# The second feed-forward matrix in one 512-column and one 256-column product instead of three of 256, in a two-block network kernel

## The chip, the cores and the metric

The kernel runs on one core of one Trainium2 chip. The metric is the device time of one execution in microseconds (us). The kernel before takes 2519.51 us, the median of three runs (2519.44 to 2521.61).

## The reference, cut to what matters

The network has a first block (a mixer and a mixture of experts), which the change does not touch, and then two layers of a second block. Each of the two layers ends in a feed-forward part on 256 positions of 1024 features:

```
for l in range(2):
    ...
    x = x + merged @ w_out[l]
    h2 = rms_norm(x, norm2_g[l])
    x = x + jnp.square(jax.nn.relu(h2 @ w_ff1[l])) @ w_ff2[l]
return x
```

`w_ff1` is 1024 x 4096, `w_ff2` is 4096 x 1024, all in float32. The change is in the product with `w_ff2`, twice per execution.

## The kernel before, in words

Features lie on the 128 partitions and the 256 positions (`T`) along the free axis, so an activation of 4096 features is 32 tiles of 128 x 256. A float32 product is made of products in the one-pass format float32r: each operand is split into a high part and a low part (value minus high part), and high x high, low weight x high operand and high weight x low operand are added into the same bank of PSUM. A bank holds 128 x 512 float32 numbers, of which these products use the first 256 columns. `halved_product` (lines 1798 to 1809) issues for each of 8 tiles of the contraction (`kt`) the three products of L1806 (high, high), L1807 (low weight, high operand) and L1808 (high weight, low operand). Each is a weight load of 128 x 128 and a product over 256 columns.

The feed-forward part of a layer walks through 18 blocks of weights of 2 MB (`j` from 0 to 17; 0 and 1 are the output matrix, 2 to 9 the first feed-forward matrix, 10 to 17 the second). For the second matrix, blocks 10 to 13 are the four contraction blocks (`kb`) of the first half of the outputs, and 14 to 17 those of the second half. In each block four banks (`i`), each for 128 output features, get 8 x 3 products, and after the last block of a half (`kb == 3`, j = 13 and 17) each bank is complete.

What sets the order around it:

- SyncE loads block j into one of two raw buffers (L1539), which is free when block j - 2 has been split.
- ScalarE copies the raw block into the high part (`ff_high`, L1877, two pieces of 128 x 2048). There are two pairs of high and low buffers, so it waits for the products of block j - 2.
- VectorE subtracts to get the low part (`ff_low`, L1884, two pieces).
- TensorE waits for the low part of block j, then issues its 96 products.
- VectorE adds each complete bank to the residual `k.h` (L2448, semaphore `h_out`), four times in j = 13 and four times in j = 17.
- In layer 0, ScalarE then makes from the new `h` the next layer's scaled input `gh` (L2105) and its square (L195), and TensorE adds up the squares with a matrix of ones (L202, `square_sum`), one such product behind each bank from the third on, for the square made two banks earlier. The next layer's first products (L1560) take `gh` tile by tile. In layer 1, TensorE transposes `h` (L172), and the result is copied and stored.

The split activation lies in one float32r array `k.act` of 80 tiles: the high part of tile m at 24 + m, the low part at 56 + m for m under 24 and at m - 24 for the last eight. ScalarE and VectorE write them during the blocks of the first matrix.

Of the kernel before, what the change touches and what calls it, by code (L numbers as in the profile page):

```python
# [11 lines left out]
ALU = mybir.AluOpType  # L12
# [4 lines left out]
T = 256  # L17
# [288 lines left out]
class Mix:  # L306


    def __init__(self, k):
        self.n1, self.uc, self.xa, self.z, self.g = k.tiles(0, 8), k.tiles(8, 8), k.tiles(16, 24), k.tiles(40, 16), k.tiles(56, 16)  # L310
        self.ut = k.flat(72, 8 * 286).rearrange("p (b n) -> p b n", b=8)
        self.xt = k.flat(81, 3 * 259).rearrange("p (b n) -> p b n", b=3)
        self.sg = k.tiles(52, 4)
        self.g1 = k.gain[:, 0:8]
        self.mr = k.scratch(17, 256)
        sm = k.tiles(89, 4)
        self.cs, self.dt, self.ex = sm[:, 0, :], sm[:, 1, :], sm[:, 2, :]
        self.cs_parts, self.pick_head = k.parts[:, 3, 768:1024], k.parts[:, 3, 1024:1056]
        self.rest = sm[0:32, 3, 0:128]
        self.ea = k.misc[:, 1:2]  # L320
        self.col = k.misc[:, 32:192]
        self.gt = [k.scratch(0, 768)[:, 384 * i:384 * i + 384] for i in range(2)]
        self.lb = [k.scratch(3, 1536)[:, 384 * i:384 * i + 384] for i in range(4)] + [k.scratch(21, 768)[:, 384 * i:384 * i + 384] for i in range(2)]
        self.xdt = [k.scratch(9 + 4 * i, 1024).rearrange("p (t h c) -> p t h c", t=2, h=8) for i in range(2)]
        self.ucl, self.uch, self.zl, self.zh = k.act[:, 8:16, :], k.act[:, 72:80, :], k.act[:, 40:56, :], k.act[:, 24:40, :]
        self.yc, self.tmp = k.tiles(16, 8), k.tiles(82, 2)
        self.ycl, self.ych = k.act[:, 16:24, :], k.act[:, 0:8, :]


def halves(k, j, shape):  # L330
# [1071 lines left out]
class Layer:  # L1402


    def __init__(self, k, l):
        self.n, self.gh = k.tiles(0, 8), k.tiles(8, 8)
        self.norm = k.tiles(91, 1)[:, 0, :]
        self.oa, self.ob, self.oc = k.tiles(8, 4), k.tiles(12, 4), k.tiles(16, 4)
        self.cq, self.ckv, self.gq, self.gk, self.gr, self.su = (k.tiles(at, n) for at, n in ((20, 3), (23, 2), (25, 2), (27, 2), (29, 4), (33, 4)))
        self.gv = k.flat(37, 1024).rearrange("p (t n) -> p t n", t=2)  # L1410
        self.gate = k.tiles(41, 24)
        self.kpe = k.misc[:, 192:256].rearrange("p (t n) -> p t n", t=2)
        self.lr = k.tiles(89, 1)[:, 0, :]

        self.qt = k.scratch(0, 2048).rearrange("p (h n) -> p h n", h=8)
        self.kt = k.scratch(8, 2048).rearrange("p (h n) -> p h n", h=8)
        self.qm = k.scratch(16, 768).rearrange("p (h n) -> p h n", h=8)
        self.km = k.scratch(19, 768).rearrange("p (h n) -> p h n", h=8)
        self.pt = [k.scratch(24 + 2 * i, 512).rearrange("p (s n) -> p s n", s=4) for i in range(2)]
        self.v = k.flat(65, 1024).rearrange("p (t h n) -> p t h n", t=2, h=8)  # L1420
        self.sc = [k.scratch(16 + 4 * i, 1024).rearrange("p (h n) -> p h n", h=4) for i in range(2)]
        self.sq = k.scratch(22, 768).rearrange("p (h n) -> p h n", h=8)
        self.sm = k.tiles(90, 1)[:, 0, :]
        self.rope = k.tiles(91, 2)

        self.bc = k.scratch(28, 512).rearrange("p (t n) -> p t n", t=2)
        self.x = k.scratch(30, 512).rearrange("p (t n) -> p t n", t=2)
        self.eb, self.enb, self.ke, self.gqt, self.gkt, self.ket = (k.scratch(2 * i, 512).rearrange("p (t n) -> p t n", t=2) for i in range(6))
        self.st = k.scratch(14, 768).rearrange("p (i n c) -> p i n c", i=2, n=3)
        self.at = k.scratch(17, 512).rearrange("p (b n) -> p b n", b=2)  # L1430
        self.gsq, self.groot, self.ginv = (k.scratch(at, 1024).rearrange("p (h n) -> p h n", h=4) for at in (20, 24, 0))

        self.bt = [k.flat(57 + 2 * i, 512).rearrange("p (t n) -> p t n", t=4) for i in range(2)]
        self.ct = [k.flat(61 + 2 * i, 512).rearrange("p (s n) -> p s n", s=16) for i in range(2)]
        buf = [k.flat(69 + 2 * i, 512).rearrange("p (q n) -> p q n", q=2) for i in range(8)]
        self.sn, self.cs, (self.pr, self.pi, self.sx, self.sy) = buf[0:2], buf[2:4], buf[4:8]
        self.sg = k.tiles(69, 4)
        self.lsq, self.lroot, self.linv = k.scratch(0, 1280).rearrange("p (t n) -> p t n", t=5), k.scratch(5, 256), k.scratch(6, 256)
        f = k.flat(83, 512)
        names = ("lr", "st", "a", "b", "kr", "r", "th", "dn", "e", "s1", "sh", "re", "im", "m2", "cr", "ci", "u", "w")  # L1440
        self.p = {n: f[:, 16 * i:16 * i + 16] for i, n in enumerate(names)}
        self.p["mag"], self.p["ph"] = k.misc[:, 32:48], k.misc[:, 48:64]

        self.mg, self.tmp, self.mgl, self.mgh = k.tiles(20, 8), k.tiles(28, 2), k.act[:, 60:68, :], k.act[:, 68:76, :]
        self.nh, self.nl = k.act[:, 8:16, :], k.act[:, 16:24, :]
        self.high = [k.act[:, 24 + m, :] for m in range(32)]
        self.low = [k.act[:, (56 + m if m < 24 else m - 24), :] for m in range(32)]
        self.relu, self.hsq = k.tiles(80, 2), k.tiles(82, 2)


# [91 lines left out]
def layer_pe(k, e, l, emptied_by):  # L1542
    v = Layer(k, l)
    n = v.n
# [267 lines left out]
    for j in range(10):  # L1812
        e.wait_ge(*k.at("ff_low", 2 * (NSPLIT * l + j + 1)))
        for i in range(4):
            m = 4 * j + i
# [12 lines left out]
    for half in range(2):  # L1828
        bs = [wide.take(("ff2", 8 * l + 4 * half + i)) for i in range(4)]
        for kb in range(4):  # L1830
            j = 10 + 4 * half + kb
            e.wait_ge(*k.at("ff_low", 2 * (NSPLIT * l + j + 1)))
            e.wait_ge(*k.at("hid_low", 32 * l + 8 * kb + 8))
            for i in range(4):
                halved_product(bs[i], j, i, lambda kt: (v.low[8 * kb + kt], v.high[8 * kb + kt]), kb == 0, kb == 3)
                if kb == 3:
                    m = 4 * half + i
                    wide.until(bs[i], *k.at("h_out", 8 * l + m + 1))
                    if l == 0 and m >= 2:
                        square_sum(k, e, SQ["in1"] + m - 2, ROOT["in1"], m == 2, False)  # L1840
    if l:
        for n in range(4):
            b = wide.take(("out", n))
# [276 lines left out]
def layer_ve(k, e, o, l):  # L2120
# [292 lines left out]
    for j in range(NSPLIT):  # L2413
        if j == 0:
            ff_low(k, o, l, 1)
        elif j == 2:
            inv = inverse(k, o, ROOT[f"mid{l}"])
            o.after()
            for m in range(8):
                o.done(e.scalar_tensor_tensor(v.n[:, m, :], k.h[:, m, :], k.par(f"n2g{l}")[:, m:m + 1], inv, ALU.mult, ALU.mult), k.s("n_mid"))  # L2420
            for m in range(8):
                e.wait_ge(*k.at("n_high", 8 * l + m + 1))
                o.done(e.tensor_tensor(v.nl[:, m, :], v.n[:, m, :], v.nh[:, m, :].bitcast(F32), ALU.subtract), k.s("n_low"))  # L2423
            ff_low(k, o, l, 3)
        elif j < NSPLIT - 1:
            ff_low(k, o, l, j + 1)
        if l == 0 and j == 11:
            for part in range(5):
                space_steps_ve(k, e, o, 1, part)
        for i in range(4):  # L2430
            m = 4 * j + i
            if j < 2:
                e.wait_ge(*k.at("mm_ff", 72 * l + m + 1))
                o.done(e.tensor_tensor(k.h[:, m, :], k.pb[k.bank["ff", 72 * l + m]][:, 0:T], k.h[:, m, :], ALU.add), k.s("h_mid"))
            elif j < 10:
                m -= 8
                if m:
                    low_done[(m - 1) % 2] = hid_low(m - 1)
                e.wait_ge(*k.at("relu", 32 * l + m + 1))
                if m >= 2:  # L2440
                    o.after(low_done[m % 2])
                o.done(e.tensor_tensor(v.hsq[:, m % 2, :], v.relu[:, m % 2, :], v.relu[:, m % 2, :], ALU.mult), k.s("hid_sq"))
                if m == 31:
                    hid_low(31)
            elif j in (13, 17):
                m = 4 * (j // 17) + i
                e.wait_ge(*k.at("mm_ff", 72 * l + (56 if j == 13 else 72) - 3 + i))
                o.done(e.tensor_tensor(k.h[:, m, :], k.pb[k.bank["ff2", 8 * l + m]][:, 0:T], k.h[:, m, :], ALU.add), k.s("h_out"))  # L2448
    if l:
        for n in range(4):  # L2450
            if n % 2:
# [149 lines left out]
```

## Time and profile before

| | |
|---|---|
| median of three runs | 2519.51 us (2519.44 to 2521.61) |
| the profiled execution: its own time | 2519.78 us |
| the profiled execution: its span, first to last instruction | 2518.0 us |
| TensorE busy, share of the span | 2116.3 us, 84% |
| VectorE busy | 1004.6 us, 40% |
| ScalarE busy | 670.1 us, 27% |
| mean granted TensorE clock | 0.92 of 2.4 GHz |

Busy time of TensorE counts a matmul from its start to its modelled end, and matmuls overlap. So the time that a product costs in a stream is read from the distance of two starts, not from the duration of one. Weight loads are recorded on a row of their own (PEld), and a plain float32 matmul appears as two records with two passes over its columns each. A granted clock of 1.00 is 2.4 GHz, and one of 0.50 is 1.2 GHz.

### The profile page before, as it was taken

How to read it: one execution, taken by the hardware profiler on the slowest of the kernel's cores; microseconds unless marked ns; L12 is line 12 of the kernel's file. 1: busy time of each engine (PE TensorE's matmuls, PEld its weight loads, DVE VectorE, ACT ScalarE, POOL GpSimd, SP SyncE). 2: the span in 40 equal slices, each digit the busy share in tenths (PEclk: the TensorE clock that was granted, in tenths of full speed). 3: DMA queues.
4: the chain of work that ended last, by engine and by line, in shares of the span. 5: the costliest groups of instructions: out<-in, count | busy, mean ns of one | idle time of the engine just before them, and what ended most of it. 6: DMA issues, size and time to landing. Idle time of an engine off the chain costs nothing.

```text
span 2518.0 us, 32134 instructions
## 1 busy us (share of the span) xinstructions
PE 2116.3 (84%) x13155; PEld 1574.6 (63%) x13155; DVE 1004.6 (40%) x2031; ACT 670.1 (27%) x1121; POOL 27.6 (1%) x47
## 2 busy tenths in 40 slices
PE   6999999766766666776666799979999999889999
PEld 4888789533333333333333466769899857678999
DVE  1577856310001111100000346863665348745653
ACT  2127854200000000000000123622554216523542
POOL 0000000000000000000000200000000200000000
PEclk8999999798888788888888899989999999999999
DMA  8435654899999999999999823314355425123452
GB/s 319 150 136 180 228 168 151 366 419 420 419 419 420 420 419 419 420 420 420 419 420 419 287 92 103 116 62 168 139 182 187 113 77 184 68 100 134 168 195 91
DMA packets 174502, 631.87 MB, mean 251 GB/s; under 512 B 9792, under 2 KB 28768, under 8 KB 125200
## 3 DMA queue, kind: packets, MB, share of 16 engines
q1 hardware_dynamic: 173008, 628.48, 64.2%
q0 software_dynamic: 1344, 1.28, 0.3%
q8 instruction: 107, 1.75, 0.3%
q14 instruction: 43, 0.35, 0.0%
HBM read 628.69 MB, written 1.05 MB: 250 GB/s over the span
## 4 chain that ended last, share of the span: by engine, by line
PE 58%; DMA 18%; SPq 10%; DVE 9%; ACT 3%; issue 2%; DVEq 0%; ACTq 0%
PE pb L177 25%; DMA ring<-in_w 12%; SPq L972 9%; PE pb L1806 6%; PE pb L1807 6%; PE pb L1808 6%; DMA ar<-in_w 5%; PE pb L1059 4%; PE pb L1085 2%; PE pb L497 1%; PE pb L496 1%; PE pb L498 1%; DVE ar L2338 1%; PE pb L202 1%; PE pb L1032 1%
## 5 line engine op out<-in xcount | busy, mean ns | idle before, releaser
L177 PE MATMUL pb<-ar,ring 128*128 128x256 f32 (+1 forms) x2864 | 660.4, 390 | 43.4 <-ACT ar L1969 16.0
L177 PEld LDWEIGHTS pb<-ar,ring 128*128 128x128 f32 (+1 forms) x2864 | 551.5, 195 | 139.7 <-issue 35.8
L1806 PE MATMUL pb<-act,parts 128*128 128x256 f32 x1152 | 331.9, 288 | 12.1 <-DVE act L2423 12.1
L1807 PE MATMUL pb<-act,parts 128*128 128x256 f32 x1152 | 328.3, 285 | 0.0
L1808 PE MATMUL pb<-act,parts 128*128 128x256 f32 x1152 | 328.1, 285 | 0.0
L1059 PE MATMUL pb<-ring,ar 128*32 128x512 f32 x1448 | 245.5, 689 | 90.1 <-DMA ring<-in_w 66.3
L1806 PEld LDWEIGHTS pb<-act,parts 128*128 128x128 f32 x1152 | 222.2, 193 | 13.3 <-issue 12.9
L1807 PEld LDWEIGHTS pb<-act,parts 128*128 128x128 f32 x1152 | 222.3, 193 | 0.5
L1808 PEld LDWEIGHTS pb<-act,parts 128*128 128x128 f32 x1152 | 222.2, 193 | 0.0
L1085 PE MATMUL pb<-ring,ar 128*32 128x512 f32 x704 | 152.8, 847 | 76.1 <-DMA ring<-in_w 55.9
L1884 DVE TENSOR_TENSOR parts<-ring,parts 128x2048 fp32r<-128x2048 f32 x72 | 161.8, 2288 | 111.3 <-ACT parts L1877 111.3
L1059 PEld LDWEIGHTS pb<-ring,ar 128*32 128x32 f32 x1448 | 63.7, 124 | 213.5 <-issue 212.8
L1286 DVE TENSOR_TENSOR ar<-ar,pb 128x512 f32<-128x512 f32 x16 | 11.0, 687 | 424.8 <-PE pb L1059 424.8
L1139 ACT ACTIVATE ar<-pb 128x512 f32<-128x512 f32 x16 | 9.6, 597 | 587.8 <-PE pb L1085 587.8
L1059 PE MATMUL pb<-ar 128*32 128x512 f32 x600 | 131.1, 696 | 36.3 <-DMA ring<-in_w 22.5
L177 PE MATMUL pb<-ar 128*128 128x128 f32 x512 | 126.5, 424 | 41.9 <-DVE ar L1263 39.6
L177 PEld LDWEIGHTS pb<-ar 128*128 128x128 f32 x512 | 123.5, 335 | 56.2 <-DVE ar L1263 53.9
L1877 ACT ACTIVATE parts<-ring 128x2048 fp32r<-128x2048 f32 x72 | 133.5, 1901 | 79.0 <-PE pb L1808 76.3
L1085 PEld LDWEIGHTS pb<-ring,ar 128*32 128x32 f32 x704 | 37.6, 147 | 154.9 <-issue 154.0
L1294 DVE COPY ar<-pb 128x512 f32<-128x512 f32 x16 | 11.1, 692 | 274.3 <-PE pb L1085 274.3
L1085 PE MATMUL pb<-ar 128*32 128x512 f32 x320 | 86.8, 820 | 35.7 <-DMA ring<-in_w 21.1
L730 DVE SCALAR_TENSOR_TENSOR ar<-ar,par 128x256 f32<-128x256 f32 x240 | 104.7, 477 | 0.0
(377 smaller groups left out, 2463.6 us busy)
## 6 DMA issues: line engine op xcount, KB each, us to landing
ring<-in_w SPq DMA_DIRECT2D x269, 1024.0 KB, 26.9
ar<-in_w SPq DMA_DIRECT2D x115, 1024.0 KB, 26.9
ring<-in_w_in SPq DMA_DIRECT2D x36, 2048.0 KB, 7.9
ring<-in_w_ff SPq DMA_DIRECT2D x32, 2048.0 KB, 8.8
ring<-in_w_ada SPq DMA_DIRECT2D x12, 2048.0 KB, 12.7
ring<-in_w_ssm_out SPq DMA_DIRECT2D x4, 2048.0 KB, 8.8
ring<-in_w_out SPq DMA_DIRECT2D x4, 2048.0 KB, 7.9
ring<-in_w_cv_out SPq DMA_DIRECT2D x2, 2048.0 KB, 7.9
```

The lines of the kernel that those rows point to most:

```text
L177: ins = e.matmul(out, l, r, start=(i == 0), stop=(i == len(pairs) - 1))
L202: e.matmul(k.pb[SUMS][:, 0:T], k.con("ones"), k.tiles(85 + g % 2, 1)[:, 0, :], start=first, stop=last).then_inc(k.s("squared_sum"), 1)
L496: e.matmul(k.pb[b][:, 0:T], wh[:, j, c0:c0 + 128], xh[:, j, :], start=(j == 0), stop=False)
L730: made[m] = o.done(e.scalar_tensor_tensor(uc[:, m, :], ut[:, m, j:j + T], cw[:, m, j:j + 1], uc[:, m, :], ALU.mult, ALU.add), k.s("taps") ...
L972: e.dma_start(half_slot(k, n, [128, kt, 2048 // kt]), src).then_inc(k.s(f"expert{n % HALVES}"), 16)
L1059: ins = e.matmul(k.pb[b][32 * j:32 * j + 32, :], v.xg[i][:, kt, 32 * j:32 * j + 32], w[j][:, m, :], start=(kt == 0), stop=(kt == 7))
L1085: ins = e.matmul(k.pb[yb[c]][32 * j:32 * j + 32, :], v.ht[i][:, kt, 32 * j:32 * j + 32], w[j][:, m, 512 * c:512 * c + 512], start=(kt == 0 ...
L1806: e.matmul(k.pb[b][:, 0:T], wh[:, kt, c0:c0 + 128], xh, start=(first and kt == 0), stop=False)
L1807: e.matmul(k.pb[b][:, 0:T], wl[:, kt, c0:c0 + 128], xh, start=False, stop=False)
L1808: ins = e.matmul(k.pb[b][:, 0:T], wh[:, kt, c0:c0 + 128], xl, start=False, stop=(last and kt == 7))
L1877: o.done(o.e.activation(high[:, 4 * i:4 * i + 4, :], raw[:, 4 * i:4 * i + 4, :], ACT.Copy), k.s("ff_high"))
L1884: o.done(o.e.tensor_tensor(low[:, 4 * i:4 * i + 4, :], raw[:, 4 * i:4 * i + 4, :], high[:, 4 * i:4 * i + 4, :].bitcast(F32), ALU.subtract) ...
```

## The change

In the blocks of the second matrix, the products of the high weights with the high and with the low operand become one product of 512 columns: its moving operand is a pattern of two runs of 256 columns in `k.act` (the tile that lies lower comes first), and its output is a whole bank. The product of the low weights with the high operand stays, and goes into the first 256 columns. So there are two weight loads and two products for each tile instead of three and three. The two halves of the bank are two partial sums of the same 128 x 256 outputs. VectorE adds first the one and then the other to `k.h`; the second addition waits for the first and signals `h_out`. The last tile of a half's last block issues the narrow product first and the wide one last. The output matrix and the first feed-forward matrix keep `halved_product`.

```
+def both_halves(k, low, high):
+    first, second = (low, high) if low < high else (high, low)
+    return k.act[:, first:second + 1:second - first, :]
+
+def wide_product(k, e, b, wl, wh, both, xh, first, last):
+    p = k.pb[b][:, :].rearrange("p (a n) -> p a n", a=2)
+    if not last:
+        e.matmul(p, wh, both, start=first, stop=False)
+        return e.matmul(k.pb[b][:, 0:T], wl, xh, start=False, stop=False)
+    e.matmul(k.pb[b][:, 0:T], wl, xh, start=False, stop=False)
+    return e.matmul(p, wh, both, start=False, stop=True)
...
+        self.both = [both_halves(k, 56 + m if m < 24 else m - 24, 24 + m) for m in range(32)]
...
+            wl, wh = halves(k, j, [8, 512])
             for i in range(4):
-                halved_product(bs[i], j, i, lambda kt: (v.low[8 * kb + kt], v.high[8 * kb + kt]), kb == 0, kb == 3)
+                for kt in range(8):
+                    m = 8 * kb + kt
+                    ins = wide_product(k, e, bs[i], wl[:, kt, 128 * i:128 * i + 128], wh[:, kt, 128 * i:128 * i + 128], v.both[m], v.high[m],
+                                       kb == 0 and kt == 0, kb == 3 and kt == 7)
+                ins.then_inc(k.s("mm_ff"), 1)
...
-                o.done(e.tensor_tensor(k.h[:, m, :], k.pb[k.bank["ff2", 8 * l + m]][:, 0:T], k.h[:, m, :], ALU.add), k.s("h_out"))
+                p = k.pb[k.bank["ff2", 8 * l + m]]
+                t = o.done(e.tensor_tensor(k.h[:, m, :], p[:, 0:T], k.h[:, m, :], ALU.add))
+                o.done(o.after(t).tensor_tensor(k.h[:, m, :], p[:, T:2 * T], k.h[:, m, :], ALU.add), k.s("h_out"))
```

How it stands on TensorE where the second matrix of layer 0 begins: first before, then with the change (L340 and L341 are the first two matmuls of `wide_product`, L1823 to L1825 the lines of `halved_product`, which moved down in the file):

```order
L1807 MATMUL pb<-act,parts 128x256
L1808 MATMUL pb<-act,parts 128x256
L1806 MATMUL pb<-act,parts 128x256
L1807 MATMUL pb<-act,parts 128x256
L1808 MATMUL pb<-act,parts 128x256
L1806 MATMUL pb<-act,parts 128x256
L1807 MATMUL pb<-act,parts 128x256
L1808 MATMUL pb<-act,parts 128x256
```

```order
L1824 MATMUL pb<-act,parts 128x256
L1825 MATMUL pb<-act,parts 128x256
L340 MATMUL pb<-act,parts 128x512
L341 MATMUL pb<-act,parts 128x256
L340 MATMUL pb<-act,parts 128x512
L341 MATMUL pb<-act,parts 128x256
L340 MATMUL pb<-act,parts 128x512
L341 MATMUL pb<-act,parts 128x256
```

Three rows of 256 columns for a tile have become one of 512 and one of 256, in the same place and behind the same waits; TensorE issues 512 matmuls fewer in all.

VectorE in the second matrix of layer 0, first before, then with the change (L1884 and L1906 are the subtraction of `ff_low`, L2448 and L2471 the addition of the bank's first 256 columns, L2472 that of its last 256):

```order
L1884 TENSOR_TENSOR parts<-ring,parts 128x2048 x4
L2448 TENSOR_TENSOR h<-pb,h 128x256 x4
L1884 TENSOR_TENSOR parts<-ring,parts 128x2048 x6
L2448 TENSOR_TENSOR h<-pb,h 128x256 x4
```

```order
L1906 TENSOR_TENSOR parts<-ring,parts 128x2048 x4
L2471 TENSOR_TENSOR h<-pb,h 128x256
L2472 TENSOR_TENSOR h<-pb,h 128x256
L2471 TENSOR_TENSOR h<-pb,h 128x256
L2472 TENSOR_TENSOR h<-pb,h 128x256
L2471 TENSOR_TENSOR h<-pb,h 128x256
L2472 TENSOR_TENSOR h<-pb,h 128x256
L2471 TENSOR_TENSOR h<-pb,h 128x256
L2472 TENSOR_TENSOR h<-pb,h 128x256
L1906 TENSOR_TENSOR parts<-ring,parts 128x2048 x6
```

Each of the 16 additions of the program has become two, one behind the other; nothing else on VectorE has moved.

## Rows read from the trace of the kernel before

**Rows 1.** The page: busy time of the engines, first of the three product lines.
```profile
PE 2116.3 (84%) x13155; PEld 1574.6 (63%) x13155; DVE 1004.6 (40%) x2031; ACT 670.1 (27%) x1121; POOL 27.6 (1%) x47
...
L1806 PE MATMUL pb<-act,parts 128*128 128x256 f32 x1152 | 331.9, 288 | 12.1 <-DVE act L2423 12.1
```

**Rows 2.** Windows, both second-matrix stages, one at the low clock: span, PE, PEld, DVE, ACT, POOL, clock, DMA share, GB/s.
```profile
1876.50:1970.80 94.30, 94.30 (x781) 94.03 (x780) 40.86 (x54) 37.15 (x39) 0.00 (x0) 1.00 0.47 167
2419.30:2511.40 92.10, 92.10 (x770) 92.08 (x768) 35.51 (x24) 26.72 (x16) 0.00 (x0) 1.00 0.36 129
...
1782.00:1787.00 5.00, 5.00 (x24) 5.00 (x25) 5.00 (x8) 3.34 (x2) 0.00 (x0) 0.50 0.00 0
```

**Rows 3.** Chain that ended last: next layer's first products, end of the program (start, us, what).
```profile
1971.37 3.45 PE pb L1560 x16
...
2511.46 0.13 PE pb L1808
2511.62 0.43 DVE h L2448
...
2512.19 1.95 PE pb L172 x16
```

**Rows 4.** Timeline around a bank's end in layer 0: start, duration, engine.
```profile
1960.88 0.59 PE L202 MATMUL pb<-ar,const 128*128 128x256 f32 x2
...
1961.12 0.47 PE L1806 MATMUL pb<-act,parts 128*128 128x256 f32 x1
1961.31 0.19 PEld L1807 LDWEIGHTS pb<-act,parts 128*128 128x128 f32 x1
1961.42 0.28 PE L1807 MATMUL pb<-act,parts 128*128 128x256 f32 x1
...
1961.66 0.28 PE L1806 MATMUL pb<-act,parts 128*128 128x256 f32 x1
1961.66 0.19 PEld L1807 LDWEIGHTS pb<-act,parts 128*128 128x128 f32 x1
...
1962.02 0.28 PE L1806 MATMUL pb<-act,parts 128*128 128x256 f32 x1
```

**Rows 5.** Timeline of TensorE, plain float32 streams elsewhere, each merged to one row.
```profile
1699.70 20.67 PE L177 MATMUL pb<-ar,ring 128*128 128x256 f32 x95
2049.82 5.74 PE L177 MATMUL pb<-ring,ar 128*128 128x512 f32 x13
1448.75 2.51 PE L177 MATMUL pb<-ring,ar 128*128 128x32 f32 x21
1564.78 0.94 PE L1616 MATMUL pb<-ring 96*128 96x128 f32 x7
```

**Rows 6.** Timeline of VectorE, layer 0: small dependent operations, splitting and additions.
```profile
1901.99 0.60 DVE L1904 TENSOR_TENSOR ar<-ar 128x16 f32<-128x16 f32 x3
...
1903.13 4.49 DVE L1884 TENSOR_TENSOR parts<-ring,parts 128x2048 fp32r<-128x2048 f32 x2
1913.36 4.49 DVE L1884 TENSOR_TENSOR parts<-ring,parts 128x2048 fp32r<-128x2048 f32 x2 [5.74 <-ACT parts L1877]
1917.77 0.75 DVE L2448 TENSOR_TENSOR h<-pb,h 128x256 f32<-128x256 f32 x2
...
1926.40 4.49 DVE L1884 TENSOR_TENSOR parts<-ring,parts 128x2048 fp32r<-128x2048 f32 x2 [2.76 <-ACT parts L1877]
```

**Rows 7.** Timeline of ScalarE, layer 0: the split in block 13, first square, last gh.
```profile
1911.34 3.72 ACT L1877 ACTIVATE parts<-ring 128x2048 fp32r<-128x2048 f32 x2 [7.80 <-PE pb L1808]
...
1918.64 0.40 ACT L195 ACTIVATE ar<-h 128x256 f32<-128x256 f32 x1
...
1971.43 0.51 ACT L2105 ACTIVATE ar<-h,par 128x256 f32<-128x256 f32 x1 [2.48 <-DVE h L2448]
```

**Rows 8.** Timeline of TensorE, block 13: the first square sum.
```profile
1919.71 0.59 PE L202 MATMUL pb<-ar,const 128*128 128x256 f32 x2
```

**Rows 9.** The page, DMA issues: KB each, us to landing.
```profile
ring<-in_w_ff SPq DMA_DIRECT2D x32, 2048.0 KB, 8.8
```

## The prediction, made before the changed kernel ran

> **What bounds the kernel now.** I read the page first. TensorE is busy for 84% of the span and VectorE for 40%, and L1806, the first of the three product lines, stands there with 1152 matmuls of 288 ns [rows 1]. Those durations overlap: they can't be added. The other two lines have as many. 1152 is 18 blocks x 4 banks x 8 tiles x 2 layers. The second matrix has 8 of the 18 blocks, so 512 of each line, 768 matmuls a layer.
>
> Then the windows over the two stages [rows 2]. In layer 1, 92.10 us hold 770 matmuls, two of them begun before: 768 steps of 120 ns. TensorE and its weight loads are busy for all of it, at a granted clock of 1.00, which is 2.4 GHz. VectorE is busy for 39% and ScalarE for 29%. Layer 0 is the same with six square sums between. The chain of waits ends in these products, one addition and the transposes [rows 3]. So the stage is bound by TensorE's stream of loads and products, and what a tile's two or three products cost in a row is what the change is worth.
>
> **What a step of 120 ns is made of.** Three products take 360 ns (1961.66 to 1962.02) [rows 4]. Two things run side by side in each step: the columns stream, and the next weights load. The same rows show their coupling. Each load is recorded as it starts with the stream of the product ahead of it (both 1961.66). The place behind the square sum shows which of the two waits for the other: L1806 is ready at 1961.12, but the next load starts only at 1961.31, when the two 216 ns records of L202 (from 1960.88) are through and L1806 can begin to stream; L1807 follows 0.11 us later. A load thus does not run ahead of the product before it: one set of weights waits at most.
>
> What each half costs alone, from plain float32, whose records make two passes over their columns [rows 5], the last record's own duration taken off:
> - 512 column passes (256 columns): (20.67 - 0.38) / 94 = 216 ns.
> - 1024 passes (512 columns): (5.74 - 0.59) / 12 = 429 ns. Half the difference of the two is 107 ns for 256 passes, and 2 to 3 ns stay over for each record. The load hides fully here.
> - 32 columns: (2.51 - 0.28) / 20 = 112 ns. The stream is far shorter, so this is the load.
> - 128 columns: (0.94 - 0.28) / 6 = 110 to 112 ns, with a stream of about 109 beside it.
>
> By these, 256 columns in one pass should stream in 109 ns and the load take 112, and the row shows 120: 8 to 11 ns more than either. At the low clock, 1.2 GHz (0.50 from 1782 to 1787), 24 products take 5.00 us [rows 2], so a step is about 0.21 us, which is 256 columns at that clock and nothing more. No row tells whether the 8 to 11 ns lie in the load (slowed while a one-pass stream reads 256 four-byte columns), in each product, or in each column. That is the whole uncertainty.
>
> **The change, part by part.**
> - *Wide product, 512 times.* Bounds: 216 ns below (512 passes of plain float32, load hidden [rows 5]); 240 above, if 512 columns cost twice 256 [rows 4]. I take 216: in every row in which the stream is longer than the load, the excess is 2 to 3 ns, and a wide stream is longer.
> - *Narrow product, 512 times.* The load of the next high weights starts with it and is longer than its stream, so it costs 112 (plain load [rows 5]) to 120 (same product now [rows 4]). I take 120, the same instruction.
> - *Sum:* 336 instead of 360 for each tile: 24 x 512 = 12.3 us less. The 512 removed loads and 512 removed products are in this. Where two wide or two narrow products meet (the last tile of a half) the sum is the same.
> - *Second addition, 16 times.* The first takes 0.43 us [rows 3]. Of three small dependent operations of 0.18 us, which take 0.60 together [rows 6], each starts 0.03 us behind the end of the one before, so 0.46 each. At the program's end the transposes wait for it: + 0.46 us. At layer 0's end the last `gh` starts at 1971.43 [rows 7] and is made by 1971.94, but the next products begin at 1971.37, run 3.45 us for 16 records [rows 3], and need the last tile for the last two, at about 1974.4: 2.4 us of cover, and 0.46 hides. In the other 14, VectorE has gaps (39% busy).
> - *A new wait in block 13 of layer 0.* TensorE's first square sum there starts at 1919.71 [rows 8]; the square is done at 1919.04 (1918.64 + 0.40 [rows 7]), 0.67 us earlier, since the addition had to wait for the split (to 1917.77 [rows 6]). The square comes 0.46 later and three banks of 8 tiles end 24 x 0.024 = 0.58 sooner: 0.37 us of waiting, + 0.4. Behind it on TensorE stand only the next bank's products. In block 17 nothing is split, and each square has two banks of time.
> - *Split and loads,* at nothing. The split made in block 13 starts with it (1911.34 [rows 7]) and ends 6.5 us later (1913.36 + 4.49 = 1917.85 [rows 6]); it must be ready when the block ends, 11.5 us now, 32 x 0.336 = 10.75 then. In block 14 it ends at 1930.9 [rows 6], 0.5 later with the additions, for a need at some 1923.3 + 10.75 = 1934.0: 2.6 us of cover. The low part for block 13 follows work for the next layer without a gap and ends at 1903.13 + 4.49 = 1907.6 [rows 6], for a need at 1911.1; that need comes three blocks sooner, 3 x 0.77 = 2.3 us, which leaves 1.2. A block of weights lands in 8.8 us [rows 9] and has a block and more. Where such cover goes, the price is how late the split is.
> - *Clock.* Granted 1.00 all through; the stretch before it is not touched. Later pauses shift by 6 us against the low-clock stretches; a step there costs some 90 ns more (0.21 us against 120), so I allow 1.5 us either way.
>
> Sum: - 12.3 + 0.46 + 0.4 = - 11.5 us on 2519.78, the profiled execution's own time (1.8 over its span): 2508.3. The median shown is 0.3 lower, so **2508.0**. A measurement of this kernel can tell 0.2% (5 us) from no change.
>
> The Trainium skill ("TensorE: Matmul & The Clock Gate", Back-to-back issue gap) puts a warm stream at N / 2.4 + 2.5 ns, 216 for 512 columns; the plain rows agree with it, and the one-pass row, 120 where it would have 109, does not. Under LDWEIGHTS it gives 128 / 1.2 = 107 ns for a load, never longer than its stream; by both figures a tile would cost 325 ns and the gain would be nearer 17 us. The measured 120 decides for me.
>
> **The rivals.**
> - *The excess belongs to each product.* Then wide is 120 + 107 = 227, a tile 347, and 13.3 x 512 = 6.8 us go; the wait in block 13 shrinks to 0.1: 2513.2. For it: the first product behind the square sum had its weights early and still took 0.11 to 0.12 [rows 4]. Against it: plain records show 2 to 3 ns.
> - *The narrow one falls to the plain load's 112,* since the excess comes from having three one-pass streams on end. A tile is 328, 16.4 us go, less 0.46 and 0.6: 2504.2.
> - *The excess belongs to each column.* Wide is 240, a tile 360, nothing is gained, and the additions stay: + 0.46, 2520.0. For it: 120.0 for 256 would be a reading rate of four-byte columns just under the clock. Against it: nothing of the kind in the plain rows, but those read each column for two passes, so they could not show it.
> - *Slower.* The one pass doesn't hold for 512 columns or for two runs, and the wide product makes two passes, as plain float32 of 512 columns does: 429 ns [rows 5], a tile 549, + 189 x 512 = 97 us: 2617. It decides from 240 ns on: above that each ns costs 0.51 us. Against it: the bank's 512 columns are one run in PSUM, and each run of the operand is as long as today's.
> - *The change does not do what it says:* excluded by the order, 512 columns stand there.
>
> **How the numbers follow.** My forecast 0.46; excess per product 0.23; narrow at 112 0.09; per column 0.16; two passes 0.03; other 0.03. The likeliest is 2508.0. The range takes in all up to the per-column case, for both bounds of the wide product's price: 2504.0 to 2520.5. Faster by over 5 us: 0.46 + 0.09 + three quarters of the 0.23 (its gain of 6.2 is near the line) = 0.72. Within: the rest of that, 0.16 and 0.01 = 0.23. Slower: 0.05.
>
> **What the profile after would show.** Steps: a load behind each product's start; wide to narrow 216, 227 or 240 ns apart, narrow to wide 112 or 120. Stage of layer 1: 256 x 0.336 = 86.0 us instead of 92.1 (88.7 or 92.2 for the rivals). A wait of some 0.4 us ahead of the first square sum in block 13. At the end, two additions 0.46 apart. I am wrong if the wide product is past 225 ns, or if ScalarE's copy or VectorE's subtraction ends a wait of TensorE in blocks 11 to 17.

## The result, and the profile after

The changed kernel takes 2516.48 us (median of 20 runs, 2513.44 to 2519.05). The kernel before, on the same chips, takes 2520.41 us (20 runs, 2517.52 to 2523.22). The ratio is 0.9984 with a 95% interval of 0.9978 to 0.999: 3.9 us or 0.16% less, inside the 0.2% that the prediction counts as no change. The forecast was 2508.0, 11.5 us less. The time lies in the range, which reached up to a case without any gain, but the gain is a third of the forecast.

The page of the profiled execution (its time 2516.38 us): span, engines, and the two matmuls of a tile in the new order.

```profile
span 2514.6 us, 31126 instructions
...
PE 2112.1 (84%) x12643; PEld 1546.3 (61%) x12643; DVE 1011.6 (40%) x2047; ACT 670.1 (27%) x1121; POOL 27.5 (1%) x47
...
L340 PE MATMUL pb<-act,parts 128*128 128x512 f32 x496 | 176.0, 399 | 0.0
...
L341 PE MATMUL pb<-act,parts 128*128 128x256 f32 x496 | 138.9, 280 | 0.0
```

The change does what it says: TensorE issues 512 matmuls and 512 loads less than in [rows 1], VectorE 16 operations more. The durations of the two product lines overlap, so what a product costs is read from starts. Here is the timeline of TensorE in layer 1 (start, duration, engine):

```profile
2450.03 0.40 PE L340 MATMUL pb<-act,parts 128*128 128x512 f32 x1
...
2450.27 0.28 PE L341 MATMUL pb<-act,parts 128*128 128x256 f32 x1
...
2450.27 0.19 PEld L340 LDWEIGHTS pb<-act,parts 128*128 128x128 f32 x1
...
2450.39 0.40 PE L340 MATMUL pb<-act,parts 128*128 128x512 f32 x1
2450.63 0.28 PE L341 MATMUL pb<-act,parts 128*128 128x256 f32 x1
2450.75 0.40 PE L340 MATMUL pb<-act,parts 128*128 128x512 f32 x1
2450.98 0.28 PE L341 MATMUL pb<-act,parts 128*128 128x256 f32 x1
2451.09 0.40 PE L340 MATMUL pb<-act,parts 128*128 128x512 f32 x1
```

Wide to narrow is 0.24, 0.24, 0.23, narrow to wide 0.12, 0.12, 0.11; three tiles take 1.06 us (2450.03 to 2451.09), 353 ns each, where three took 1.08 before. Over the stage the mean is 236 ns from wide to narrow and 117 from narrow to wide; over both layers it is 235 and 116.5. The narrow one is where the forecast put it (120); the wide one was to take 216. The windows over the two stages, to be held against [rows 2] (span, PE, PEld, DVE, ACT, POOL, clock, DMA share, GB/s):

```profile
1877.80:1970.10 92.30, 92.30 (x526) 80.27 (x525) 43.97 (x62) 37.19 (x39) 0.12 (x1) 1.00 0.49 171
2417.20:2507.30 90.10, 90.10 (x513) 78.23 (x512) 38.50 (x31) 26.74 (x16) 0.00 (x0) 1.00 0.38 132
...
1926.00:1958.00 32.00, 32.00 (x187) 27.99 (x186) 13.48 (x6) 10.53 (x6) 0.00 (x0) 1.00 0.50 174
```

In layer 1, 256 tiles take 90.1 us, with TensorE busy for all of it at a granted clock of 1.00, as before. Weight loads are no longer busy throughout: 78.2 us of 90.1, where it was 92.08 of 92.10. The third row lies in the second half of layer 0: 186 loads in 32.00 us are 93 tiles of 344 to 347 ns. There a tile costs less, with the same instructions, than in layer 1.

The end of the program, to be held against [rows 3]; first the last product's start, then the two additions and the transposes:

```profile
2507.31 0.39 PE L343 MATMUL pb<-act,parts 128*128 128x512 f32 x1
2507.74 0.42 DVE L2471 TENSOR_TENSOR h<-pb,h 128x256 f32<-128x256 f32 x1 [1.93 <-PE pb L343]
2508.20 0.42 DVE L2472 TENSOR_TENSOR h<-pb,h 128x256 f32<-128x256 f32 x1
...
2508.77 0.41 PE L172 MATMUL pb<-const,h 128*128 128x128 f32 x2 [1.07 <-DVE h L2472]
```

From the first addition to the transposes it is 1.03 us, where it was 0.57 (2511.62 to 2512.19): the + 0.46 of the forecast. In block 13 of layer 0, the first square sum, against [rows 8]; the first line is the load of that square sum before the change, the others are with it:

```profile
1919.60 0.31 PEld L202 LDWEIGHTS pb<-ar,const 128*128 128x128 f32 x2
...
1919.72 0.40 ACT L195 ACTIVATE ar<-h 128x256 f32<-128x256 f32 x1
...
1919.90 0.39 PE L343 MATMUL pb<-act,parts 128*128 128x512 f32 x1
...
1920.18 0.30 PEld L202 LDWEIGHTS pb<-ar,const 128*128 128x128 f32 x2 [0.20 <-ACT ar L195]
1920.18 0.70 PE L202 MATMUL pb<-ar,const 128*128 128x256 f32 x2
...
1920.95 0.28 PE L341 MATMUL pb<-act,parts 128*128 128x256 f32 x1
```

The square is done at 1920.12 (1919.72 + 0.40), and the load of the square sum waits for it, as the releaser in brackets says. From the start of the last product ahead of the square sum to the start of the second one behind it, it is 1.05 us (1919.90 to 1920.95); without the second addition (below) it is 0.90. The new wait is there, and costs 0.15 us instead of 0.4. At layer 0's end:

```profile
1969.76 0.59 PE L202 MATMUL pb<-ar,const 128*128 128x256 f32 x2
...
1970.18 1.67 PE L1577 MATMUL pb<-ar,ring 128*128 128x256 f32 x7
...
1970.41 0.42 DVE L2472 TENSOR_TENSOR h<-pb,h 128x256 f32<-128x256 f32 x1
1970.87 0.51 ACT L2127 ACTIVATE ar<-h,par 128x256 f32<-128x256 f32 x1 [2.44 <-DVE h L2472]
```

The next layer's products (L1577) begin at 1970.18, ahead of the last addition and the last `gh`, and no wait of TensorE stands there: the second addition is hidden. Between 1870 and 1971 us the trace lists no wait of TensorE for the split or its copy.

**Where the 3.4 us between the two spans lie.** The second matrix of layer 0, from its first product to the next layer's first, takes 92.40 us (1877.78 to 1970.18) for 94.69 before (1876.51 to 1971.20): - 2.3. The second matrix of layer 1 with its additions, to the transposes, takes 91.59 (2417.18 to 2508.77) for 92.93 (2419.26 to 2512.19): - 1.3. The work between them, 447.00 for 448.06, gives - 1.1, and what lies ahead of the changed place + 1.3. The sum is - 3.4. The last two are not the change's own work. So the change is worth 3.6 us, and repeated runs show 3.9 (above) and 4.2 (below).

### The profile page after: what moved, and what is told of

Same layout as the page of the kernel before. It is cut to its first block, busy times and chain, and to the rows that moved or that the text cites. A ratio compares the mean times of both kernels' runs of the same rounds, so it can differ in the third digit from the quotient of the medians.

```text
span 2514.6 us, 31126 instructions
## 1 busy us (share of the span) xinstructions
PE 2112.1 (84%) x12643; PEld 1546.3 (61%) x12643; DVE 1011.6 (40%) x2047; ACT 670.1 (27%) x1121; POOL 27.5 (1%) x47
## 3 DMA queue, kind: packets, MB, share of 16 engines
HBM read 628.69 MB, written 1.05 MB: 250 GB/s over the span
## 4 chain that ended last, share of the span: by engine, by line
PE 57%; DMA 18%; SPq 12%; DVE 8%; ACT 3%; issue 2%; DVEq 0%; ACTq 0%
PE pb L177 25%; DMA ring<-in_w 12%; SPq L988 11%; DMA ar<-in_w 5%; PE pb L340 5%; PE pb L1075 4%; PE pb L1823 3%; PE pb L1824 3%; PE pb L1825 3%; PE pb L341 2%; PE pb L1101 1%; PE pb L513 1%; PE pb L512 1%; PE pb L514 1%; PE pb L202 1%
## 5 line engine op out<-in xcount | busy, mean ns | idle before, releaser
L1906 DVE TENSOR_TENSOR parts<-ring,parts 128x2048 fp32r<-128x2048 f32 x72 | 161.8, 2289 | 107.8 <-ACT parts L1899 107.8
L1823 PE MATMUL pb<-act,parts 128*128 128x256 f32 x640 | 186.0, 291 | 12.1 <-DVE act L2445 12.1
L1824 PE MATMUL pb<-act,parts 128*128 128x256 f32 x640 | 183.4, 287 | 0.0
L1825 PE MATMUL pb<-act,parts 128*128 128x256 f32 x640 | 183.2, 286 | 0.0
L340 PE MATMUL pb<-act,parts 128*128 128x512 f32 x496 | 176.0, 399 | 0.0
L1075 PE MATMUL pb<-ar 128*32 128x512 f32 x600 | 133.7, 705 | 29.7 <-DMA ring<-in_w 18.4
L341 PE MATMUL pb<-act,parts 128*128 128x256 f32 x496 | 138.9, 280 | 0.0
L1823 PEld LDWEIGHTS pb<-act,parts 128*128 128x128 f32 x640 | 125.2, 196 | 13.2 <-issue 12.9
L1824 PEld LDWEIGHTS pb<-act,parts 128*128 128x128 f32 x640 | 125.3, 196 | 0.3
L1825 PEld LDWEIGHTS pb<-act,parts 128*128 128x128 f32 x640 | 125.2, 196 | 0.0
## 6 DMA issues: line engine op xcount, KB each, us to landing
ar<-in_w SPq DMA_DIRECT2D x115, 1024.0 KB, 26.8
```

The source lines that it names most:

```text
L340: e.matmul(p, wh, both, start=first, stop=False)
L341: return e.matmul(k.pb[b][:, 0:T], wl, xh, start=False, stop=False)
L1075: ins = e.matmul(k.pb[b][32 * j:32 * j + 32, :], v.xg[i][:, kt, 32 * j:32 * j + 32], w[j][:, m, :], start=(kt == 0), stop=(kt == 7))
L1823: e.matmul(k.pb[b][:, 0:T], wh[:, kt, c0:c0 + 128], xh, start=(first and kt == 0), stop=False)
L1824: e.matmul(k.pb[b][:, 0:T], wl[:, kt, c0:c0 + 128], xh, start=False, stop=False)
L1825: ins = e.matmul(k.pb[b][:, 0:T], wh[:, kt, c0:c0 + 128], xl, start=False, stop=(last and kt == 7))
```

## The experiments

The questions: why 235 and not 216, and were the small terms right? In these kernels lines move, so the wide and narrow products are told by their shapes, 128x512 and 128x256. "Tile" is one wide and one narrow product, and "stage" the second matrix of layer 1, from its first product to the last one. Where one run stands against one run, a microsecond or two between the whole times says nothing, and the distances of starts decide.

### One run of 512 columns

```
-  wide_product(..., v.both[m], v.high[m], ...)
+  wide_product(..., k.act[:, 24 + 8 * kb + min(kt, 6):26 + 8 * kb + min(kt, 6), :], v.high[m], ...)
```

> The wide product takes as its moving operand two neighbouring tiles of high parts, one run of 512 columns, instead of two runs of 256 far apart (so the products with the low operand are not the right ones; widths, loads and order are those of the change). If the jump between the two runs costs the 19 ns that the wide product has over 216, its step falls from 235 to about 216 ns and a tile from 353 to about 334. If the excess comes with the columns (four-byte columns in one pass stream slower than the clock) or from the weight load beside the stream, the step stays at 235 and the tile at 353.

The tile is 353 again (wide 235.8, narrow 117.3), the stage 90.14 us, the time 2518.49 (before: 2521.22). The jump between the two runs of the operand costs nothing.

### The narrow product left out

```
+  ins = e.matmul(p, wh[:, kt, 128 * i:128 * i + 128], v.both[m], start=kb == 0 and kt == 0, stop=kb == 3 and kt == 7)
```

> The narrow products with the low weights are left out; 256 wide products a layer follow each other, each with one weight load. If the excess belongs to the columns or to the load beside them, each step is 235 ns and the second-matrix stage of layer 1 has 256 x 0.235 = 60.2 us of products. If it comes from the change between wide and narrow, the steps fall towards 216 (55.3 us).

A window and the merged timeline row of wide products alone:

```profile
2425.00:2450.00 25.00, 24.60 (x109) 20.38 (x109) 16.47 (x15) 11.17 (x6) 0.00 (x0) 1.00 0.48 168
...
2436.63 3.56 PE L1856 MATMUL pb<-act,parts 128*128 128x512 f32 x15
```

15 products from 2436.63 take 3.56 us; less the last one's own 0.40 it is 3.16 for 14 steps, 226 ns. The mean of the stage's steps is 227.1, without five (306 to 901 ns) around its waits for the split and for an addition: with a third of its columns gone, TensorE catches up with VectorE. The whole time, 2463.39, holds such waits and prices no product. So a wide product among its like costs 226 to 227, neither 216 nor 240, and some 9 ns of the 236 come from the narrow one beside it.

### Half as many weight columns, and a quarter

```
+  n = 128 if first or last else 64          # the other kernel: 32
+  e.matmul(k.pb[bs[i]][0:n, :].rearrange("p (a n) -> p a n", a=2), whi, v.both[m], start=first, stop=False)
+  ins = e.matmul(k.pb[bs[i]][0:n, 0:T], wli, v.high[m], start=False, stop=False)
```

> Both products use 64 of the 128 columns of weights (the other 64 outputs are left out), except the first and the last tile of a half. The load is half as long, the streams are the same. If the load beside the stream causes the excess, wide falls from 235 to about 226 or less and narrow from 117 to 109 to 112. If the columns cause it, wide stays at 235 and narrow at 116 to 118, a tile at 350 or more.

> As the run with 64 columns of weights, with 32 (the other 96 outputs are left out). If the weight load beside the stream is what slows it, wide falls further, from 228 to 216 to 222, and narrow from 113 to 109 to 111. If a four-byte stream has an extra of its own, wide stays at 228 and narrow at 113.

With 64 columns:

```profile
2450.05 0.39 PE L1861 MATMUL pb<-act,parts 128*64 128x512 f32 x1
2450.05 0.13 PEld L1862 LDWEIGHTS pb<-act,parts 128*64 128x64 f32 x1
2450.27 0.27 PE L1862 MATMUL pb<-act,parts 128*64 128x256 f32 x1
...
2450.39 0.39 PE L1861 MATMUL pb<-act,parts 128*64 128x512 f32 x1
```

A load is recorded with 0.13 us instead of 0.19. The wide product falls to 228.1, the narrow one to 113.3: a tile of 341, a stage of 87.31, 2512.69 us. With 32 columns the load has 0.11, and the products take 228 and 116, no less: 87.93 and 2510.14. A shorter load takes away what the alternation adds to the wide product, but not the 12 ns over 216 that are left.

### Bfloat16 operands

Both products get constant bfloat16 operands of the same shapes:

```
+  x, w16 = k.const_t[:, 0:256].bitcast(BF16), k.const_t[:, 128:192].bitcast(BF16)
+  e.matmul(k.pb[bs[i]][:, :], w16, x, start=kb == 0 and kt == 0, stop=False)
+  ins = e.matmul(k.pb[bs[i]][:, 0:T], w16, x[:, 0:T], start=False, stop=kb == 3 and kt == 7)
```

> Both products of the second matrix take constant two-byte (bfloat16) operands of the same shapes, so the outputs are meaningless: 512 and 256 columns in one pass, 128 columns of weights. If the excess is the reading of four-byte columns in one pass, wide takes 216 and narrow 109 ns, a tile 325. If it belongs to any one-pass stream into PSUM or to each product, wide stays near 235 and narrow near 117.

```profile
2449.95 0.38 PE L1856 MATMUL pb<-const 128*128 128x512 bf16 x1
2450.16 0.27 PE L1857 MATMUL pb<-const 128*128 128x256 bf16 x1
...
2450.27 0.38 PE L1856 MATMUL pb<-const 128*128 128x512 bf16 x1
2450.27 0.10 PEld L1857 LDWEIGHTS pb<-const 128*128 128x128 bf16 x1
```

215.4 and 109.6 ns, tile after tile, with no pattern over three tiles; 2500.08 us (before: 2521.22). The order (but for the last tile of a half), the bank, the number of columns and of loads are those of the change. The format differs, in the stream and in the weights (a load is recorded with 0.10 us for 0.19), and the whole excess is gone. The operands are also constants read from one place; the place is tried in float32r below, the constant values are not.

### 384 columns

```
+  e.matmul(k.pb[bs[i]][:, 0:384].rearrange("p (a n) -> p a n", a=2), whi, v.both[m][:, :, 0:192], start=False, stop=False)
```

> The wide product has 384 columns (two runs of 192) instead of 512; 64 columns of each operand are left out. Streaming alone would be 160 + 2.5 = 162 ns. If the extra is per load, the step is 162 + 11 to 19 = 173 to 181; if it goes with the columns read beside a load (11 ns at 256, 19 at 512), 177; narrow stays at 117 to 120.

```profile
2449.80 0.34 PE L1860 MATMUL pb<-act,parts 128*128 128x384 f32 x1
2449.98 0.28 PE L1861 MATMUL pb<-act,parts 128*128 128x256 f32 x1
2450.09 0.34 PE L1860 MATMUL pb<-act,parts 128*128 128x384 f32 x1
```

The wide product takes 176.2 (174 to 182), the narrow one 117.3; stage 75.46, time 2485.63. 384 columns at 2.4 GHz are 160 ns, so the excess is 16; at 512 it is 236 - 213 = 23, and at 256 it is 117 - 107 = 10. So in alternation it goes nearly with the columns. Taken as a tile, 293.5 ns for 640 columns (266.7) are 26.8 over, which would also be two fixed prices of 13.4. This run leaves both rivals standing.

### Narrow products among themselves

Six of eight tiles have only the narrow product, with 64 weight columns:

```
+  if kt == 0 or kt == 7:
+      ins = wide_product(...)
+  else:
+      ins = e.matmul(k.pb[bs[i]][0:64, 0:T], wl[:, kt, 128 * i:128 * i + 64], v.high[m], start=False, stop=False)
```

> In six of eight tiles the wide product is left out and the narrow one has 64 columns of weights, so that narrow products with half a load follow each other. In the kernel before, with the full load, the step is 120. If the load beside the stream causes the extra, the step falls to 109 to 114; if 256 one-pass columns of four bytes need 120 by themselves, it stays at 120.

```profile
2432.28 0.85 PE L1859 MATMUL pb<-act,parts 128*64 128x256 f32 x6
2432.97 0.40 PE L340 MATMUL pb<-act,parts 128*128 128x512 f32 x1
```

Six steps in 0.69 us are 115 ns each, 117 for the first ones and 113 for the last, against 120 with 128 weight columns. The load has a part in the narrow product's price. The time, 2457.75, holds 9 us of waits for the split and prices no product.

### All wide products of a bank first, then the narrow ones

The same products in another order: for each bank of each block 8 wide, then 8 narrow.

```
+  for kt in range(8):
+      e.matmul(p, wh[:, kt, ...], v.both[8 * kb + kt], start=kb == 0 and kt == 0, stop=False)
+  for kt in range(8):
+      ins = e.matmul(k.pb[bs[i]][:, 0:T], wl[:, kt, ...], v.high[8 * kb + kt], start=False, stop=kb == 3 and kt == 7)
```

> The same products as the change, but for each bank and block the eight wide ones first and then the eight narrow ones. If the extra time lies in two four-byte readers side by side (the columns and the next weights), the steps depend on the neighbour only through that load: wide behind wide 228 ns as in the run with wide products alone, narrow behind narrow 120, a tile 348 instead of 353, 2.6 us less than the change over the program. If a product has a fixed price of its own, a tile stays at 353.

```profile
2449.15 1.11 PE L1859 MATMUL pb<-act,parts 128*128 128x256 f32 x8
2450.11 2.00 PE L1856 MATMUL pb<-act,parts 128*128 128x512 f32 x8
2451.95 1.12 PE L1859 MATMUL pb<-act,parts 128*128 128x256 f32 x8
```

8 wide products take 1.84 us (230), 8 narrow ones 0.96 (120). Inside the eight, the wide ones start 233, 236, 228, 233, 231, 226, 227, 227 ns apart and the narrow ones 113, 119, 120 and 120 on. So there is a settled price, 227 and 120, and a passage to it after each change of width: five wide products, or two narrow ones. In alternation the starts never settle. Time 2515.79 (7 runs), ratio 0.9973 (0.9962 to 0.9984).

### The same over whole blocks, and the change again

In the first three of a half's four blocks 32 wide and then 32 narrow products are issued, in the last one 8 and 8 for each bank. The change itself ran beside it once more, unedited.

> In the first three blocks of each half all 32 wide products come first and then all 32 narrow ones; the last block keeps eight and eight for each bank. In the run with groups of eight the steps settle (wide from 234 to 227, narrow from 114 to 120) within some six products behind each change of kind. If each one-pass product has a fixed extra of 11 ns and the change of kind costs on top, a tile here is 227 + 120 = 347 to 348 in those blocks, 1 us less than the groups of eight over the program and 3 us less than the change. If it was chance, tiles stay at 349 to 353.

> The change itself, timed on the same chip as the grouped orders: 0.9984 of the kernel before, 353 ns a tile in the second-matrix stage of layer 1, and 0.46 us more at the end.

```profile
2425.38 4.00 PE L1865 MATMUL pb<-act,parts 128*128 128x256 f32 x32
2429.21 7.44 PE L1855 MATMUL pb<-act,parts 128*128 128x512 f32 x32
2436.49 3.76 PE L1865 MATMUL pb<-act,parts 128*128 128x256 f32 x30
```

32 narrow products take 3.83 us (120), 32 wide ones 7.28 (227.5). The stage takes 88.91 us, that of the change 90.14. Time 2515.2 (11 runs), ratio 0.998 (0.9971 to 0.9989), and for the change again 2516.46 (11 runs), 0.9986 (0.9977 to 0.9995), before at 2520.7 (21 runs), 4.2 us more. The trace shows the gain of the order; the whole time doesn't tell the two apart, since the intervals overlap. In the change's second profile the second half of layer 0 has the 353 ns of layer 1, so the faster 346 is not in the code alone. It is not free of the place either: five profiles have float32r products of these widths in this order (the change twice, one run of 512 columns, and one addition and one place below). Three of them have 346 there and two 353, and none has 346 in layer 1 or in the first half of layer 0.

### Wide products alone, with a quarter of the weights

```
+  n = 128 if first or last else 32
+  ins = e.matmul(k.pb[bs[i]][0:n, :].rearrange("p (a n) -> p a n", a=2), wh[:, kt, 128 * i:128 * i + n], v.both[m], start=first, stop=last)
```

> Wide products alone as in the earlier run, but with 32 columns of weights for all but the first and last tile of a half (96 outputs and all low weights are left out). If the extra is the price of a 128-column load beside the stream, the settled step falls from 227 to 216 to 219. If it is the product's own, it stays at 227.

Without the steps around the waits, the mean step is 231.0 ns (225 to 235), no less than the 227.1 with full weights. The stage, 60.13 us, and the time, 2462.96, hold waits as there. The length of the load is not what keeps a settled wide product from 216.

### The second addition left out

```
-  t = o.done(e.tensor_tensor(k.h[:, m, :], p[:, 0:T], k.h[:, m, :], ALU.add))
-  o.done(o.after(t).tensor_tensor(k.h[:, m, :], p[:, T:2 * T], k.h[:, m, :], ALU.add), k.s("h_out"))
+  o.done(e.tensor_tensor(k.h[:, m, :], p[:, 0:T], k.h[:, m, :], ALU.add), k.s("h_out"))
```

> The change without the second addition (the partial sum in the last 256 columns of each bank is left out). If the second addition costs only its own length at the program's end and shortens nothing else, the transposes start 1.00 instead of 1.46 us behind the start of the last product, the product behind the first square sum of block 13 comes without its 0.10 us, and the tiles of layer 1 stay at 353 ns. If VectorE's readings of the banks hold up the products, the tiles get shorter.

Block 13's first square sum and the program's end:

```profile
1920.37 0.39 PE L343 MATMUL pb<-act,parts 128*128 128x512 f32 x1
1920.38 0.42 PEld L202 LDWEIGHTS pb<-ar,const 128*128 128x128 f32 x2
...
1920.60 0.59 PE L202 MATMUL pb<-ar,const 128*128 128x256 f32 x2
...
1921.27 0.28 PE L341 MATMUL pb<-act,parts 128*128 128x256 f32 x1
...
2507.62 0.39 PE L343 MATMUL pb<-act,parts 128*128 128x512 f32 x1
...
2508.62 0.63 PE L172 MATMUL pb<-const,h 128*128 128x128 f32 x4 [0.61 <-DVE h L2471]
```

The load of the square sum starts with the product ahead of it, and from that product to the second one behind it is 0.90 us (1920.37 to 1921.27) instead of 1.05. The transposes come 1.00 us behind the last product's start instead of 1.46. Products and stage are unchanged (236 and 117, 90.14 us). The second addition costs 0.46 + 0.15 us, and has no part in the 353. The time, 2516.23 against 2521.74, can't show half a microsecond.

### One place for all operands

All products of a block read one tile of the activation and one of the weights:

```
-  m = 8 * kb + kt
+  m = 8 * kb
+  ins = wide_product(k, e, bs[i], wh[:, 0, 0:128], wh[:, 0, 0:128], v.both[m], v.high[m], ...)
```

> The change in float32r, but all products of a block read the same tiles of the operand and the same 128 columns of weights, as in the bfloat16 run (all other data are left out). If the place of the operands mattered there, wide falls from 235 towards 216; if the format does, the steps stay at 235 and 117.

236.1 and 116.9, stage 90.14, 2515.78 us (before: 2522.72). Where the operands lie doesn't matter.

### One product in bfloat16, the other as it is

In the first kernel the narrow product has bfloat16 constants, in the second the wide one.

> The wide product as in the change (float32r), the narrow one with constant bfloat16 operands, so the low weights are left out and the sum is meaningless. Beside the wide float32r stream a bfloat16 load runs, beside the narrow bfloat16 stream a float32r load. If the extra belongs to the float32r stream, wide is 227 or more and narrow 109 to 112. If it belongs to a four-byte load beside any stream, wide is 216 and narrow 116 to 120.

> The reverse: the wide product with constant bfloat16 operands, the narrow one in float32r (the high weights are left out). If the extra belongs to the float32r stream, wide is 216 and narrow 120. If it belongs to a four-byte load beside the stream, wide is 216 plus 11 or more and narrow 109.

Timeline of the first:

```profile
2439.91 0.48 PE L1857 MATMUL pb<-act,parts 128*128 128x512 f32 x1
2440.23 0.10 PEld L1858 LDWEIGHTS pb<-const 128*128 128x128 bf16 x1 [0.15 <-issue]
2440.23 0.28 PE L1858 MATMUL pb<-const 128*128 128x256 bf16 x1
...
2440.27 0.48 PE L1857 MATMUL pb<-act,parts 128*128 128x512 f32 x1
```

The two starts of a tile are 322 and 38 ns apart, a tile 360 (2523.69 us); in the other kernel 308 and 38, 347 (2513.6 us). The bfloat16 load begins only 0.32 us behind the start of the float32r product ahead of it, not with it, and 0.31 us in the other kernel. So a change of format brings in a cost of its own, and these two runs can't say whether stream or load carries the excess.

## Why the prediction was wrong, step by step

- **The wide product's price: the step that failed.** The forecast took 216 ns, since in the plain float32 rows [rows 5] only 2 to 3 ns stood over the columns. 235 was measured (mean of both layers). The prediction called itself wrong past 225. By the sum's own working, 19 ns x 512 = 9.7 us of the gain are gone. Plain float32, with two passes a product, was the wrong neighbour for a one-pass float32r stream: the same shapes in bfloat16 took 215 and 110, and reading all operands from one place in float32r changed nothing, so the excess hangs on the format, which the plain rows could not show. The 120 in [rows 4] was the only row of the right format, with 13 ns over its 107, and the forecast laid those to the load.
- **What stands in its place.** Settled, a product costs 227 ns at 512 columns and 120 at 256. The two differ by 107, which is 256 columns at 2.4 GHz, so some 13 ns are paid for each product, 11 more than in bfloat16 (or for each load, since every product here has one). That is the first rival's mechanism, and its numbers, but only for products among their like, and it rests on two widths; no 384 columns were measured settled. On top comes the passage after a change of width: 236 and 117 in alternation in layer 1, 353 a tile for 347. The first rival's 2513.2 was thus missed by 6 ns x 512 = 3.1 us, and the per-column rival's 240 did not come.
- **The narrow product** at 120 came out at 116.5, 3.5 ns x 512 = 1.8 us to the better. Its kinder bound, 112, was near only in the first narrow product after wide ones (113).
- **The sum:** 12.3 - 9.7 + 1.8 = 4.4 us. Counted by tiles it is the same: 353 for 360 is 7 x 512 = 3.6, and 6.5 ns more in the 128 tiles of layer 0's second half give 0.8. Less 0.46 and 0.15 that leaves 3.8 us. The trace has 3.6, the runs 3.9 and 4.2. So the sum holds once the wide product has its measured price.
- **The second addition** cost + 0.46 at the end and nothing at layer 0's end, as forecast, and leaving it out gave the same number back.
- **The wait in block 13** was forecast with 0.4 and took 0.15. The place was right, the working only in part. Three banks of 8 tiles end 24 x 7 ns = 0.17 us sooner, not 0.58, and with that alone its sum is 0.46 + 0.17 - 0.67: no wait. The prediction took the start of the square sum for the moment when the square is needed, but its load waits for it. That load stood 0.11 us ahead of the square sum before (1919.60 for 1919.71), and stands 0.22 ahead with the wide product last (1920.38 for 1920.60 in the run with one addition). So it is luck that the 0.15 lies near the 0.1 that the rival named.
- **Split, loads and clock** at nothing: no TensorE wait in these blocks, granted clock 1.00 in both stages; the work between the stages moved by 1.1 us, inside the 1.5 allowed.
- **The chances.** 0.72 for a gain over 0.2% was too much, given that the prediction itself said that no row tells where the 8 to 11 ns lie. Both rivals without a gain near the forecast had a row of the right format behind them, the favourite only rows of another.

The Trainium skill ("TensorE: Matmul & The Clock Gate", Back-to-back issue gap) puts a warm product at N / 2.4 + 2.5 ns. The bfloat16 run agrees with it, 215.4 and 109.6 where it has 215.8 and 109.2, and its tile of 325 is the figure that the prediction worked out by the page. For float32r the runs give 227 and 120 at best, and that decides here.

What stays open: whether the four-byte stream or the four-byte load carries the 11 ns, why a wide product takes five of its like to settle, and why some executions run half a layer at 346 ns a tile. The load's length alone is not it: 32 weight columns still left 228 to 231 for the wide product, though with 64 columns the tile fell to 341 and the narrow product among its like to 113. Against the load speak the plain float32 rows: their loads of 128 x 128 are recorded with the same 0.19 us, and only 2 to 3 ns stand over the columns [rows 5]. But their streams make two passes, so this is a hint and no proof.

## What to carry to other kernels

Price a product by a row of its own format and number of passes; a row of another format is a bound, never the favourite. Merging two float32r products that share weights saved one fixed price of some 13 ns per merge at best, and no time for the load, which is hidden anyway: here 13 of 360 ns a tile at best, and half of that was lost again to the alternation of widths. If products of two widths feed the same banks, issue them in runs; that gave 0.9 and 1.2 us of 90 in the trace of a stage here, though no difference that whole times can tell.

## What the runs showed of the hardware that was not expected

- A one-pass float32r product has a fixed excess of some 11 ns over bfloat16 of the same shape, at 256 (120 for 110) and at 512 columns (227 for 215).
- The price of a product depends on the width of those ahead of it: behind narrow ones, wide products take 233, 236, 228, 233, 231 and only then 227; behind wide ones, narrow products take 113, 119 and then 120. In alternation the starts repeat over three tiles: 241 and 120, 236 and 113, 233 and 117.
- The same instructions in the second half of layer 0 run in one of two rhythms, 353 or 346 ns a tile, and which one it is differs between executions (three profiles of five had 346).
- A bfloat16 load behind a float32r product does not start with that product's stream but 0.31 to 0.32 us later: a tile takes 360 or 347 ns in mixed formats, where float32r by itself has 353 and bfloat16 325.
